# mLSTM heads processed in half-sequence segments, two segments in flight in the program order

## The chip, the cores and the metric

The kernel runs on all 8 cores of one Trainium2 chip. Each core takes one prompt of 2048 tokens and 16 of the 128 decode samples; there is no traffic between cores, and all cores run the same program. The time is device microseconds of the slowest core.

## The reference, cut to what matters

One decoder layer: a normed input is projected once to q, k, v, output gate and gates of four mLSTM heads (width 128 each) and to a short-convolution group; their outputs are concatenated and projected back; a squared-ReLU MLP, a gated side input and a final norm follow. The mLSTM part, per head and chunk of tokens, is

```python
b = jnp.cumsum(fc, axis=1)
dlog = b[:, :, None, :] - b[:, None, :, :] + ic[:, None, :, :]      # causal
m_t = jnp.maximum(m_inter, jnp.max(dlog, axis=2))
scores = jnp.einsum('bthd,bshd->btsh', qc, kc) * jnp.exp(dlog - m_t)
num = einsum(scores, vc) + decay * einsum(qc, C)
den = jnp.sum(scores, axis=2) + decay * einsum(qc, n)
h = num / jnp.maximum(jnp.abs(den), jnp.exp(-m_t))
C_new = cdec * C + einsum(w, kc, vc);  n_new = cdec * n + einsum(w, kc)
```

and then, per head, an RMS norm of h, times a learned scale and sigmoid of the output gate.

## The kernel before, in words

The program is written as lists of instructions, one list for each engine (PE, ACT, DVE, POOL, SP). `S.op(engine, ...)` appends one instruction to the list of its engine and derives the semaphore waits from the names it reads and writes. So the order in which the Python code calls `S.op` is the order in which each engine runs its own list, and an instruction that waits holds up everything behind it on its engine. One rule matters below: a read of a PSUM bank counts as a write of it (lines 75 to 77), so two readers of one bank run one after the other in the order of the code, even on different engines. Banks are handed out in turn by `bank()`, eight in all.

The stages are: norm of x and transposes (hT); gates; convolution; the four mLSTM heads (lines 657 to 825); output projection with the decode samples; MLP; gated side input and output. The head stage starts when the weights of head 0 have landed and ends before the barrier at line 829.

For each head h the code runs, one after the other:

- **kvo projection** (lines 687 to 701). For each of 16 tiles of 128 tokens, eight accumulating matmuls of 384 columns (k, v and gate side by side), then three readers of the bank: ACT copies k (L694), DVE copies v (L697), ACT takes tanh of the gate (L700). After the 16 tiles a group for the samples (L704, L706).
- The weights of the next head are requested on POOL's queue (L654), and the broadcast of the row `g` on SP's (L711).
- **Pass 1 with the feature-major projection** (`pass12`, `fm_proj`, lines 714 to 748). Pass 1 goes over 16 chunks: DVE scales k (L721), PE multiplies by v, ACT copies the product (L728), DVE steps the state `Cst` (L732), ACT stores it as bf16 (L736). `fm_proj` makes q and k in feature-major form, 4 + 4 groups of eight 512-column matmuls, evacuated by ACT (L671) and DVE (L675) in turn. The two generators are advanced alternately: one 512-column group to two steps of pass 1.
- **Pass 2** (lines 750 to 782), 16 chunks, software-pipelined over three steps: scores on PE, `exp` on ACT (L756), causal mask on POOL (L759), product on DVE (L766), two matmuls on PE (L771, L772), scaling on ACT (L777), sum on DVE (L780).
- **Post** (lines 788 to 823), over the whole sequence at once: three small DVE operations, five DVE operations of 2048 elements a partition (L796, L798, L799, L804, L806), a power on POOL (L802) in the middle, 16 transposes on PE (L813), and two evacuations into `mixT` (L817 on ACT, L821 on DVE).

The next head's kvo projection stands behind all of that in PE's list. Nearly all matmuls have the line of the helper, L387.

Of the kernel before, what the change touches and what calls it, by code (L numbers as in the profile page):

```python
# [8 lines left out]
ALU = mybir.AluOpType  # L9
# [4 lines left out]
SEQ = 2048  # L14
NT = 16
# [193 lines left out]
def build(debug=None, stop=None):  # L209
# [31 lines left out]
    with ExitStack() as st:  # L241
# [29 lines left out]
        def done(tag):  # L271
            if stop == tag:
                raise _Stop()

        try:
# [366 lines left out]
            o_ti = A.alloc(2 * 129); tmpi = [A.f32(o_ti + i * 129, [129]) for i in range(2)]
            o_Cs = A.alloc(2 * 129); Cst = [A.f32(o_Cs + i * 129, [129]) for i in range(2)]
            o_Cb = A.alloc(16 * 65); Cb_all = A.bf16(o_Cb, [16, 130])
            o_sm2 = A.alloc(64); hsm = A.f32(o_sm2, [4, 16])
            hmix = og_t
# [10 lines left out]
            load_head_w(0)  # L657
            for h in range(4):
                S.region = 'headp'
                wi = h % 2; wbuf = wbufs[wi]  # L660
                S.op('pool', lambda e: e.memset(v_aug[:, :, 128:130], 1.0), writes=['v_one'])
                done('h%da' % h)
                def fm_proj(h=h, wi=wi, wbuf=wbuf):
                    for jj, dstT, sc in ((0, qT, QSCALE), (1, kT, 1.0)):
                        for tb in range(4):
                            b = bank()
                            mm_group(Pf(b), [(wbuf[:, kc, jj, :], hT[:, kc, tb * 512:(tb + 1) * 512]) for kc in range(8)],
                                     hT_reads(gs=[tb]) + [('wbuf', wi, jj)], b)
                            nm = 'qT' if jj == 0 else 'kT'
                            if tb % 2 == 0:  # L670
                                S.op('act', lambda e, b=b, dstT=dstT, tb=tb, sc=sc: e.activation(  # L671
                                    out=dstT[:, tb * 512:(tb + 1) * 512], in_=Pf(b), func=AF.Copy, scale=sc),
                                    reads=[PSR(b)], writes=[(nm, tb)])
                            else:
                                S.op('dve', lambda e, b=b, dstT=dstT, tb=tb, sc=sc: e.tensor_scalar(  # L675
                                    out=dstT[:, tb * 512:(tb + 1) * 512], in0=Pf(b), scalar1=sc, scalar2=None, op0=ALU.mult),
                                    reads=[PSR(b)], writes=[(nm, tb)])
                            yield
                            yield
# [6 lines left out]
                done('h%db' % h)  # L686
                for t in range(NT):
                    b = bank()
                    mm_group(Pf(b)[:, 0:384], [(hT[:, kc, t * 128:(t + 1) * 128], wbuf[:, kc, 1:4, :]) for kc in range(8)],
                             hT_reads(gs=[t // 4]) + [('wbuf', wi, jj) for jj in (1, 2, 3)], b)  # L690
                    import os
                    VAR = int(os.environ.get('KVAR', '7'))
                    if VAR & 1:
                        S.op('act', lambda e, b=b, t=t: e.activation(out=k_tm[:, t, :], in_=Pf(b)[:, 0:128], func=AF.Copy),  # L694
                             reads=[PSR(b)], writes=[('k_tm', t)])
                    if VAR & 2:
                        S.op('dve', lambda e, b=b, t=t: e.tensor_copy(out=v_aug[:, t, 0:128], in_=Pf(b)[:, 128:256]),  # L697
                             reads=[PSR(b)], writes=[('v_aug', t)])
                    if VAR & 4:
                        S.op('act', lambda e, b=b, t=t: e.activation(out=og_t[:, t, :], in_=Pf(b)[:, 256:384], func=AF.Tanh, scale=0.5),  # L700
                             reads=[PSR(b)], writes=[('og_t', t)])
                done('h%dc' % h)
                b = bank()
                mm_group(Pf(b)[0:NS, 0:512], [(hT[:, kc, SEQ:TC], wbuf[:, kc, 0:4, :]) for kc in range(8)],  # L704
                         hT_reads(gs=[4]) + [('wbuf', wi, jj) for jj in range(4)], b)
                S.op('act', lambda e, b=b, h=h: e.activation(out=zsh_all[0:NS, h, :], in_=Pf(b)[0:NS, 0:512], func=AF.Copy),  # L706
                     reads=[PSR(b)], writes=[('zsh', h)])
                done('h%dproj' % h)
                if h + 1 < 4:
                    load_head_w(h + 1)  # L710
                S.op('sp', lambda e, h=h: e.dma_start(  # L711
                    out=gbc, in_=bass.AP(tensor=gscr_t, offset=h * 128, ap=[[0, 128], [512, 16], [1, 128]])),
                    reads=['gscr'], writes=['gbc'], dma=True)
                def pass12(h=h):
                    S.op('pool', lambda e: e.memset(Cst[0], 0.0), writes=[('Cst', 0)])
                    S.op('pool', lambda e: e.memset(Cb_all[:, 0, :], 0.0), writes=[('Cb', 0)])
                    dcb = {}
                    for i in range(NT + 2):
                        if i < NT:
                            c = i; i3 = c % 2  # L720
                            S.op('dve', lambda e, i3=i3, c=c, h=h: e.tensor_scalar(out=kw[i3], in0=k_tm[:, c, :], scalar1=tokq[:, 1, c, h:h + 1],  # L721
                                                                                   scalar2=None, op0=ALU.mult),
                                 reads=[('k_tm', c), 'tokq'], writes=[('kw', i3)])
                            b3 = bank(); dcb[c] = b3
                            mm_group(Pf(b3)[:, 0:129], [(kw[i3], v_aug[:, c, 0:129])], [('kw', i3), ('v_aug', c), 'v_one'], b3)
                        if 0 <= i - 1 < NT:
                            c = i - 1
                            S.op('act', lambda e, c=c, b3=dcb[c]: e.activation(out=numaug[:, c, :], in_=Pf(b3)[:, 0:129], func=AF.Copy),  # L728
                                 reads=[PSR(dcb[c])], writes=[('numaug', c)])
                        if 0 <= i - 2 < NT:  # L730
                            c = i - 2; j0_ = c % 2; j1_ = (c + 1) % 2
                            S.op('dve', lambda e, j0_=j0_, j1_=j1_, c=c, h=h: e.scalar_tensor_tensor(  # L732
                                out=Cst[j1_], in0=Cst[j0_], scalar=cdec_bc[:, c, h:h + 1], in1=numaug[:, c, :], op0=ALU.mult, op1=ALU.add),
                                reads=[('numaug', c), ('Cst', j0_), 'cdec_bc'], writes=[('Cst', j1_)])
                            if c < NT - 1:
                                S.op('act', lambda e, j1_=j1_, c=c: e.activation(out=Cb_all[:, c + 1, 0:129], in_=Cst[j1_], func=AF.Copy),  # L736
                                     reads=[('Cst', j1_)], writes=[('Cb', c + 1)])
                        yield
# [415 lines left out]
```

How the kernel before makes its waits and increments, by code:

```python
            def body(eng):  # L131
                waited = {}
                def wait(s, key, val):
                    if waited.get(key, 0) >= val:
                        return
                    eng.wait_ge(s, val)
                    waited[key] = val
                for i, rec in enumerate(sched.ops[e]):
                    for d in sorted(rec['deps']):
                        de, di = d
                        if de == 'pe' and e == 'pe':
                            continue
                        prod = sched.ops[de][di]
                        if prod['dma']:
                            wait(dsem[prod['dsem']], ('d', prod['dsem']), prod['dval'])
                        else:
                            wait(sem[de], ('c', de), rank[d])
                    if rec['dma']:
                        k = rec['dsem']
                        if rec['dval'] > 16:
                            wait(dsem[k], ('d', k), rec['dval'] - 16)
                        inst = rec['fn'](eng)
                        inst.then_inc(dsem[k], 16)
                    else:
                        inst = rec['fn'](eng)
                        if (e, i) in needed:
                            inst.then_inc(sem[e], 1)
                if e == final_wait_eng:
                    for k in range(NDMASEM):
                        if sched.dma_cnt[k] > 0:
                            wait(dsem[k], ('d', k), 16 * sched.dma_cnt[k])
```

## Time and profile before

| | us |
|---|---|
| median of 2 runs | 1409.15 (1379.16 and 1439.14) |
| the profiled execution | 1385.41 |
| span of its slowest core, 3 | 1383.7 |
| PE busy in the span | 979.3 (71%) |
| DVE busy | 668.2 (48%) |
| ACT busy | 416.2 (30%) |
| four heads, from their first matmul to the request for the output weights | 228.5 to 552.9 |

A page of the profile lists busy times, a row of engines against time, the chain of work that ended last, and groups of instructions by line. Times within one execution are microseconds from the start of the span. The granted clock of PE is written as a share of 2.4 GHz, so 0.50 is 1.2 GHz and 1.00 is 2.4 GHz; a stretch that holds both shows a mean.

### The profile page before, as it was taken

What the parts mean: (1) busy time and instruction counts of PE and PEld (TensorE: products, weight loads), DVE (VectorE), ACT (ScalarE), POOL (GpSimd) and SP (SyncE); (2) the same over time, 40 slices, a digit from 0 to 9 for tenths busy, and PEclk for the clock granted to TensorE, in tenths of its full rate; (3) what the DMA queues carried; (4) which work ended last, traced back from release to release, by engine and by line L of the source; (5) the groups of instructions that cost most, each with busy time, mean ns of one, the idle gap of its engine ahead of it and who ended that gap; (6) DMA issues with size and microseconds to landing.
All of it is one profiled execution on the core that took longest, in us unless ns stands there. A gap on an engine that the chain in (4) does not pass through costs nothing.

```text
span 1383.7 us, 19267 instructions; the slowest of 8 cores (1367.8 to 1383.7 us)
## 1 busy us (share of the span) xinstructions
PE 979.3 (71%) x5384; PEld 490.1 (35%) x5384; DVE 668.2 (48%) x1339; ACT 416.2 (30%) x962; POOL 110.9 (8%) x165
## 2 busy tenths in 40 slices
PE   0429863829476472387613999999999999981797
PEld 0414332414243231144302444444444444431443
DVE  0416550363634536045523374655647566471497
ACT  6512111434425243011246303021120211207554
POOL 0110001030111102000000000000000000000033
PEclk9859986959678695687755899999999999995699
DMA  8155637034040100613351653321212210000033
GB/s 245 3 36 32 30 25 69 1 24 41 3 61 4 31 3 1 123 49 106 93 114 28 89 84 66 61 51 31 31 31 44 49 31 1 1 1 0 1 123 124
DMA packets 85434, 67.06 MB, mean 48 GB/s; under 512 B 43634, under 2 KB 73090, under 8 KB 84818
## 3 DMA queue, kind: packets, MB, share of 16 engines
q0 software_dynamic: 46096, 28.86, 18.1%
q1 hardware_dynamic: 39234, 36.98, 10.2%
q8 instruction: 46, 0.75, 0.2%
q14 instruction: 58, 0.48, 0.1%
HBM read 81.63 MB, written 13.08 MB: 68 GB/s over the span
## 4 chain that ended last, share of the span: by engine, by line
PE 62%; DMA 12%; DVE 9%; ACT 8%; issue 6%; POOL 1%; SPq 1%; DVEq 0%; ACTq 0%; POOLq 0%
PE psum L387 55%; DMA arena<-w_in 3%; PE psum L353 3%; ACT arena L326 3%; ACT arena L340 2%; DMA arena<-w_out 2%; DMA arena<-wvscr 2%; DMA arena<-xp 1%; DMA arena<-pp 1%; DVE arena L936 1%; ACT arena L934 1%; ACT arena L777 1%; PE psum L893 1%; DMA arena<-sconv 1%; DVE arena L766 1%
## 5 line engine op out<-in xcount | busy, mean ns | idle before, releaser
L387 PE MATMUL psum<-arena 128*128 128x512 bf16 (+5 forms) x4588 | 892.1, 352 | 83.0 <-DMA arena<-w_in 34.1
L387 PEld LDWEIGHTS psum<-arena 128*128 128x128 bf16 (+1 forms) x4588 | 411.6, 100 | 544.6 <-issue 138.6
L1042 DVE TENSOR_TENSOR arena<-arena,psum 128x512 f32<-128x512 f32 (+1 forms) x272 | 185.8, 687 | 45.9 <-PE psum L387 41.9
L1029 ACT ACTIVATE arena<-psum 128x512 f32<-128x512 f32 (+1 forms) x160 | 78.8, 513 | 355.0 <-PE psum L387 355.0
L1031 DVE TENSOR_TENSOR arena<-arena,psum 128x512 bf16<-128x512 f32 (+1 forms) x160 | 90.6, 583 | 129.5 <-ACT arena L1029 129.5
L353 PE MATMUL psum<-arena 128*128 128x128 bf16 x384 | 42.7, 310 | 142.8 <-ACT arena L340 142.8
L353 PEld LDWEIGHTS psum<-arena 128*128 128x128 bf16 x384 | 40.0, 146 | 145.7 <-issue 145.7
L326 ACT ACTIVATE arena<-arena 128x1024 bf16<-128x1024 f32 (+1 forms) x51 | 53.9, 1056 | 48.2 <-SPq L63 37.0
L697 DVE CAST arena<-psum 128x128 bf16<-128x128 f32 x64 | 18.7, 292 | 99.8 <-ACT arena L694 99.8
L813 PE MATMUL psum<-arena 128*128 128x128 bf16 x64 | 7.5, 310 | 70.8 <-DVE arena L806 70.8
L359 DVE TENSOR_SCALAR arena<-psum,arena 128x512 bf16<-128x512 bf16 x48 | 23.2, 484 | 41.1 <-PE psum L353 41.1
L934 ACT ACTIVATE arena<-arena 128x128 f32<-128x128 f32 x64 | 22.8, 395 | 66.7 <-DVE arena L936 65.7
L732 DVE SCALAR_TENSOR_TENSOR arena<-arena 128x129 f32<-128x129 f32 x64 | 22.5, 351 | 39.7 <-ACT arena L728 37.5
L861 DVE TENSOR_TENSOR arena<-arena,psum 128x512 f32<-128x512 f32 (+1 forms) x34 | 22.5, 684 | 38.0 <-PE psum L387 35.8
L363 ACT ACTIVATE arena<-psum,arena 128x512 bf16<-128x512 bf16 x48 | 33.0, 687 | 24.6 <-PE psum L353 24.0
L936 DVE SCALAR_TENSOR_TENSOR arena<-arena 128x128 f32<-128x128 f32 x64 | 20.8, 351 | 40.5 <-DMA arena<-wvscr 32.0
L329 DVE TENSOR_SCALAR arena<-arena 128x17 f32<-128x17 f32 x3 | 0.5, 177 | 82.2 <-ACT arena L326 82.2
L771 PE MATMUL psum<-arena 128*128 128x129 bf16 x64 | 16.9, 264 | 31.1 <-DVE arena L766 29.6
L759 POOL TENSOR_SCALAR_AFFINE_SELECT arena<-arena 128x128 f32<-128x128 f32 x64 | 18.7, 292 | 249.9 <-ACT arena L756 248.8
L694 ACT ACTIVATE arena<-psum 128x128 bf16<-128x128 f32 x64 | 17.8, 278 | 53.1 <-PE psum L387 53.0
L581 DVE TENSOR_TENSOR arena<-arena,psum 128x512 f32<-128x512 f32 x16 | 11.0, 689 | 46.8 <-PE psum L387 46.8
L340 ACT ACTIVATE arena<-arena 128x1024 bf16<-128x1024 f32 (+1 forms) x27 | 29.5, 1137 | 11.0 <-POOL arena L332 11.0
(169 smaller groups left out, 686.0 us busy)
## 6 DMA issues: line engine op xcount, KB each, us to landing
arena<-xp SPq DMA_DIRECT2D x16, 512.0 KB, 12.8
arena<-w_up POOLq DMA_DIRECT2D x8, 1024.0 KB, 9.2
arena<-w_down POOLq DMA_DIRECT2D x8, 1024.0 KB, 8.9
yp<-arena SPq DMA_DIRECT2D x16, 512.0 KB, 2.6
arena<-w_in POOLq DMA_DIRECT2D x28, 256.0 KB, 19.0
arena<-gscr SPq DMA_DIRECT2D x4, 1024.0 KB, 19.0
arena<-wvscr SPq DMA_DIRECT2D x4, 1024.0 KB, 5.0
sCo<-arena SPq DMA_DIRECT2D x4, 1024.0 KB, 5.3
```

The costliest lines, as they stand in the source:

```text
L326: S.op('act', lambda e, t=t, r=r: e.activation(out=junk[0:r, :], in_=x_sb[0:r, t, :], func=AF.Square, accum_out=ss[0:r, t:t + 1]), reads=[ ...
L340: S.op('act', lambda e, t=t, r=r, i=i, buf=buf: e.activation(out=buf[0:r, i, :], in_=x_sb[0:r, t, :], func=AF.Copy, scale=rstd[0:r, t:t + 1]),
L353: inst = e.transpose(out=Pb(b)[:, i * 128:(i + 1) * 128], in_=buf[:, i, kc * 128:(kc + 1) * 128], identity=identb)
L359: S.op('dve', lambda e, b=b, kc=kc, dst=dst: e.tensor_scalar(out=dst, in0=Pb(b)[:, 0:512], scalar1=gcol[:, j, kc:kc + 1], scalar2=None, op ...
L363: S.op('act', lambda e, b=b, kc=kc, dst=dst: e.activation(out=dst, in_=Pb(b)[:, 0:512], func=AF.Copy, scale=gcol[:, j, kc:kc + 1]), reads= ...
L387: inst = e.matmul(out_ap, l, r, start=(i == 0), stop=(i == n - 1))
L732: S.op('dve', lambda e, j0_=j0_, j1_=j1_, c=c, h=h: e.scalar_tensor_tensor(out=Cst[j1_], in0=Cst[j0_], scalar=cdec_bc[:, c, h:h + 1], in1= ...
L934: S.op('act', lambda e, b_=b_, i2=i2: e.activation(out=tmpC[i2], in_=sCh[:, b_, :], func=AF.Copy, scale=dbc[:, b_:b_ + 1]), reads=[SC, ('d ...
L936: S.op('dve', lambda e, b_=b_, i2=i2: e.scalar_tensor_tensor(out=sCh[:, b_, :], in0=wvbc[:, b_, :], scalar=kTs[:, b_:b_ + 1], in1=tmpC[i2] ...
L1029: S.op('act', lambda e, b=b, rt=rt, ncol=ncol: e.activation(out=rt[:, 0:ncol], in_=Pf(b)[:, 0:ncol], func=AF.Relu), reads=[PSR(b)], writes ...
L1031: S.op('dve', lambda e, b=b, rt=rt, ncol=ncol, i2=i2, fc=fc, cs=cs: e.tensor_tensor(out=hid[i2][:, fc, cs], in0=rt[:, 0:ncol], in1=Pf(b)[: ...
L1042: S.op('dve', lambda e, b=b, t=t, r=r, nb=nb: e.tensor_tensor(out=x_sb[0:r, t, nb * 512:(nb + 1) * 512], in0=x_sb[0:r, t, nb * 512:(nb + 1 ...
```

## The change: what it does

Every scratch tile of a head is cut in two halves of 8 chunks each (1024 tokens) and exists twice, so a segment k is half s = k mod 2 of head h = k div 2, and there are eight. `seg_X(k)` issues the projections of a segment (8 kvo tiles, then two q groups and two k groups of 512 columns; for s = 0 also the groups of the samples; last the broadcast of its half of `g`). `seg_Y(k)` issues pass 1 over 8 chunks, pass 2 over 8 chunks and the post operations over 8 chunks. Both are generators that yield after each small piece: 27 pieces of Y; 17 of X for s = 0 and 14 for s = 1. `merge` advances Y(k) by two pieces, then X(k+1) by one, until both are done. The tiles q, k and so on are handled in the same form as before, by the same engines. The order inside X is changed: the kvo tiles come first and the 512-column groups last, so that those are no longer paired with pass 1. `load_head_w` for head 1, 2 and 3 is called ahead of segments 0, 2 and 4.

```diff
+            HC = 8
+            HN = HC * 128
+            qT = [A.bf16(A.alloc(HN // 2), [HN]) for i in range(2)]
...
+            gbc = [A.f32(A.alloc(HC * 128), [HC, 128]) for i in range(2)]
...
+            def seg_X(k):
+                h = k // 2; s_ = k % 2
+                wi = h % 2; wbuf = wbufs[wi]
+                S.op('pool', lambda e: e.memset(v_aug[s_][:, :, 128:130], 1.0), writes=[('v_one', s_)])
+                yield
+                for tl in range(HC):
+                    t = s_ * HC + tl
+                    b = bank()
+                    mm_group(Pf(b)[:, 0:384], [(hT[:, kc, t * 128:(t + 1) * 128], wbuf[:, kc, 1:4, :]) for kc in range(8)],
+                             hT_reads(gs=[t // 4]) + [('wbuf', wi, jj) for jj in (1, 2, 3)], b)
+                    S.op('act', lambda e, b=b, tl=tl: e.activation(out=k_tm[s_][:, tl, :], in_=Pf(b)[:, 0:128], func=AF.Copy),
+                         reads=[PSR(b)], writes=[('k_tm', s_, tl)])
+                    S.op('dve', lambda e, b=b, tl=tl: e.tensor_copy(out=v_aug[s_][:, tl, 0:128], in_=Pf(b)[:, 128:256]),
+                         reads=[PSR(b)], writes=[('v_aug', s_, tl)])
+                    S.op('act', lambda e, b=b, tl=tl: e.activation(out=og_t[s_][:, tl, :], in_=Pf(b)[:, 256:384], func=AF.Tanh, scale=0.5),
+                         reads=[PSR(b)], writes=[('og_t', s_, tl)])
+                    yield
+                for jj, dstT, sc in ((0, qT[s_], QSCALE), (1, kT[s_], 1.0)):
+                    nm = 'qT' if jj == 0 else 'kT'
+                    for tbl in range(2):
...
+                        if tbl == 0:
+                            S.op('act', lambda e, b=b, dstT=dstT, tbl=tbl, sc=sc: e.activation(
...
+                        else:
+                            S.op('dve', lambda e, b=b, dstT=dstT, tbl=tbl, sc=sc: e.tensor_scalar(
...
+                        yield
+                    if s_ == 0:
...
+                S.op('sp', lambda e: e.dma_start(
+                    out=gbc[s_], in_=bass.AP(tensor=gscr_t, offset=h * 128 + s_ * HC * 512, ap=[[0, 128], [512, HC], [1, 128]])),
+                    reads=['gscr'], writes=[('gbc', s_)], dma=True)
+                yield
+
+            def seg_Y(k):
+                h = k // 2; s_ = k % 2
...
+                for i in range(HC + 2):
+                    if i < HC:
+                        cl = i; c = s_ * HC + cl; i3 = cl % 2
+                        S.op('dve', lambda e, i3=i3, cl=cl, c=c: e.tensor_scalar(out=kw[i3], in0=k_tm[s_][:, cl, :], scalar1=tokq[:, 1, c, h:h + 1],
...
+                        mm_group(Pf(b3)[:, 0:129], [(kw[i3], v_aug[s_][:, cl, 0:129])], [('kw', i3), ('v_aug', s_, cl), ('v_one', s_)], b3)
...
+                    yield
...
+                for i in range(HC + 2):
+                    if i < HC:
...
+                        S.op('act', lambda e, i3=i3, cl=cl, c=c: e.activation(out=E[i3], in_=gbc[s_][:, cl, :], func=AF.Exp, scale=-1.0,
...
+                    yield
+                na_r = [('numaug', s_, cl) for cl in range(HC)]
...
+                S.op('dve', lambda e: e.tensor_tensor(out=hmv, in0=hmv, in1=rr.unsqueeze(2).broadcast_to([128, HC, 128]), op=ALU.mult),
+                     reads=na_r + [('rr', s_)], writes=[('hm', s_)])
+                yield
+                S.op('dve', lambda e: e.tensor_tensor(out=sq, in0=hmv, in1=hmv, op=ALU.mult), reads=[('hm', s_)], writes=[('gbc', s_)])
+                yield
...
+                S.op('pe', trh, reads=['identb'] + ogr, writes=[PSR(b)])
...
+            def merge(gy, gx, ny=2, nx=1):
                 alive = True
                 while alive:
                     alive = False
...
+                    for g_, n_ in ((gy, ny), (gx, nx)):
+                        if g_ is None:
+                            continue
+                        for _ in range(n_):
+                            try:
+                                next(g_); alive = True
+                            except StopIteration:
+                                break
+
+            load_head_w(0)
+            for _ in seg_X(0):
+                pass
+            for k in range(8):
+                if k % 2 == 0 and k // 2 + 1 < 4:
+                    load_head_w(k // 2 + 1)
+                merge(seg_Y(k), seg_X(k + 1) if k + 1 < 8 else None)
```

## Rows read from the trace of the kernel before

**Rows 1.** The first line of the page.
```profile
span 1383.7 us, 19267 instructions; the slowest of 8 cores (1367.8 to 1383.7 us)
```

**Rows 2.** By stretch: length, then busy PE, PEld, DVE, ACT, POOL, PE's clock, DMA.
```profile
228.50:310.50 82.00, 51.32 (x297) 26.97 (x298) 36.63 (x94) 32.30 (x104) 11.56 (x24) 0.77 0.22 19
...
471.80:552.90 81.10, 49.06 (x296) 26.03 (x294) 38.38 (x96) 31.78 (x104) 7.56 (x17) 0.79 0.05 7
```

**Rows 3.** The same columns: head 1's kvo, pass 1, pass 2 and post.
```profile
311.00:337.00 26.00, 26.00 (x151) 14.54 (x150) 5.71 (x20) 9.99 (x35) 0.00 (x0) 0.97 0.62 55
337.00:355.00 18.00, 13.36 (x73) 5.81 (x71) 8.76 (x29) 8.22 (x33) 0.00 (x0) 1.00 0.01 2
355.00:372.00 17.00, 7.86 (x57) 4.10 (x57) 10.07 (x38) 11.50 (x36) 4.66 (x16) 0.56 0.03 5
372.00:391.00 19.00, 2.32 (x19) 2.02 (x20) 12.71 (x11) 1.11 (x1) 6.90 (x8) 0.50 0.16 36
```

**Rows 4.** Timeline of head 1's kvo: start, duration, engine, line; one tile, the next tile's start.
```profile
314.29 0.28 ACT L694 ACTIVATE arena<-psum 128x128 bf16<-128x128 f32 x1 [0.26 <-PE psum L387]
314.66 0.29 DVE L697 CAST arena<-psum 128x128 bf16<-128x128 f32 x1 [1.01 <-ACT arena L694]
315.05 0.28 ACT L700 ACTIVATE arena<-psum 128x128 bf16<-128x128 f32 x1 [0.49 <-DVE arena L697]
315.59 0.28 ACT L694 ACTIVATE arena<-psum 128x128 bf16<-128x128 f32 x1 [0.26 <-PE psum L387]
```

**Rows 5.** Timeline of head 1's pass 1, around an evacuation by DVE.
```profile
343.44 0.69 DVE L675 TENSOR_SCALAR arena<-psum 128x512 bf16<-128x512 f32 x1 [0.56 <-PE psum L387]
344.05 0.24 DVE L721 TENSOR_SCALAR arena<-arena 128x128 bf16<-128x128 bf16 x1
344.21 0.35 DVE L732 SCALAR_TENSOR_TENSOR arena<-arena 128x129 f32<-128x129 f32 x1
344.47 0.25 DVE L721 TENSOR_SCALAR arena<-arena 128x128 bf16<-128x128 bf16 x1
344.87 0.29 PE L387 MATMUL psum<-arena 128*128 128x129 bf16 x2 [0.21 <-DVE arena L721]
```

**Rows 6.** The chain of waits in time order: the first chunk of head 1's pass 2.
```profile
356.37 0.40 ACT arena L756
...
357.29 0.30 DVE arena L766
```

**Rows 7.** Timeline of head 1's post.
```profile
375.34 2.29 DVE L798 TENSOR_TENSOR arena<-arena 128x2048 f32<-128x2048 f32 x1 [0.17 <-DVE arena L796]
377.74 2.29 DVE L799 TENSOR_REDUCE arena<-arena 128x16 f32<-128x2048 f32 x1
380.51 2.94 POOL L802 TENSOR_TENSOR arena<-arena 128x16 f32<-128x16 f32 x1 [10.61 <-DVE arena L800]
388.68 1.86 PE L813 MATMUL psum<-arena 128*128 128x128 bf16 x16 [17.71 <-DVE arena L806]
```

**Rows 8.** Single lines over the span, as minimum, median and maximum ns.
```profile
L591 DVE SCALAR_TENSOR_TENSOR arena<-arena x32: 751/753/754, 109.1 to 197.5; 128x512 f32<-128x512 f32 x32
...
L910 POOL TENSOR_TENSOR arena<-arena x4: 538/548/570, 600.0 to 689.7; 16x1 f32<-16x1 f32 x4
...
L700 ACT ACT_TABLE_LOAD  x1: 1283/1283/1283, 232.2 to 232.2; - x1
```

**Rows 9.** Clock by short stretches: a head's first microseconds, and a wait in the MLP.
```profile
310.00:312.00 2.00, 2.00 (x11) 1.16 (x10) 0.75 (x1) 0.95 (x1) 0.00 (x0) 0.50 0.81 46
312.00:314.00 2.00, 2.00 (x12) 1.11 (x11) 0.29 (x1) 0.53 (x2) 0.00 (x0) 0.86 0.61 53
...
838.00:840.00 2.00, 0.15 (x3) 0.18 (x4) 0.00 (x0) 0.82 (x2) 0.00 (x0) 1.00 0.21 48
```

**Rows 10.** DMA issues of the page: times issued, size, median us to landing.
```profile
arena<-w_in POOLq DMA_DIRECT2D x28, 256.0 KB, 19.0
arena<-gscr SPq DMA_DIRECT2D x4, 1024.0 KB, 19.0
```

More of the change, by code:

```diff
@@ L655, in load_head_w @@
                          writes=[('wbuf', wi_, jj)], dma=True)
-            load_head_w(0)
-            for h in range(4):
-                S.region = 'headp'
+            def seg_X(k):
+                h = k // 2; s_ = k % 2
                 wi = h % 2; wbuf = wbufs[wi]
[L661 to L679, printed above, removed]
@@ L685, in fm_proj @@
                              reads=[PSR(b)], writes=[('qTs', h) if jj == 0 else ('kTs', h)])
-                done('h%db' % h)
-                for t in range(NT):
+                        yield
+                if s_ == 0:
                     b = bank()
[L689 to L701, printed above, removed]
@@ L702, in build @@
-                done('h%dc' % h)
-                b = bank()
[L704 to L738, printed above, removed]
@@ L740, in build @@
-                g1 = pass12(); g2 = fm_proj()
+                    mm_group(Pf(b)[0:NS, 0:512], [(hT[:, kc, SEQ:TC], wbuf[:, kc, 0:4, :]) for kc in range(8)],
+                             hT_reads(gs=[4]) + [('wbuf', wi, jj) for jj in range(4)], b)
+                    S.op('act', lambda e, b=b: e.activation(out=zsh_all[0:NS, h, :], in_=Pf(b)[0:NS, 0:512], func=AF.Copy),
+                         reads=[PSR(b)], writes=[('zsh', h)])
+                    yield
+                S.op('sp', lambda e: e.dma_start(
+                    out=gbc[s_], in_=bass.AP(tensor=gscr_t, offset=h * 128 + s_ * HC * 512, ap=[[0, 128], [512, HC], [1, 128]])),
+                    reads=['gscr'], writes=[('gbc', s_)], dma=True)
@@ L783, in build @@
-                jf = NT % 2
-                S.op('sp', lambda e, h=h, jf=jf: e.dma_start(out=pC[h], in_=Cst[jf][:, 0:128]), reads=[('Cst', jf)], dma=True)
-                S.op('sp', lambda e, h=h, jf=jf: e.dma_start(out=pn[h].rearrange("(p o) -> p o", o=1), in_=Cst[jf][:, 128:129]),
-                     reads=[('Cst', jf)], dma=True)
-                done('h%dchunk' % h)
-                na_r = [('numaug', c) for c in range(NT)]
-                dn = hsm[:, 0, :]; rr = hsm[:, 1, :]; ss2 = hsm[:, 2, :]; rs = hsm[:, 3, :]
@@ L802, in build @@
-                S.op('pool', lambda e: e.tensor_tensor(out=rs, in0=ss2, in1=mhalf[:, 0:16], op=ALU.pow), reads=['ss2b', 'mhalf'], writes=['rs'])
-                S.op('dve', lambda e: e.tensor_scalar(out=rs, in0=rs, scalar1=0.5, scalar2=None, op0=ALU.mult), reads=['rs'], writes=['rsb'])
-                S.op('dve', lambda e: e.tensor_tensor(out=hmv, in0=hmv, in1=rs.unsqueeze(2).broadcast_to([128, 16, 128]), op=ALU.mult),
-                     reads=['hm', 'rsb'], writes=['hmn'])
-                S.op('dve', lambda e: e.scalar_tensor_tensor(out=hmix, in0=og_t, scalar=1.0, in1=hmv, op0=ALU.add, op1=ALU.mult),
-                     reads=['hmn'] + [('og_t', t) for t in range(NT)], writes=[('og_t', t) for t in range(NT)])
```

196 lines of the change are left out of this document (115 added, 81 removed).

## The prediction

> **What bounds the kernel now.** The span is 1383.7 us [rows 1] and the profiled execution 1385.41, 6.25 above the faster and 53.7 below the slower of the two runs shown; its own time is the base of every sum here, not the median of 1409.15. I read the chain of waits first: in the heads it is PE on L387, broken by four long walks through post. Then the busy times by stretch. The heads take 324.4 us, four alike of 80 to 82 (the first and the last of the four stand in [rows 2]), and in a head of 81 us PE is busy 49 to 51, DVE 37 to 38, ACT 32: no engine is the bound, the order is. By stage [rows 3]: kvo keeps PE full for 26 us; pass 1, paired with the 512-column groups, keeps it 74% busy; pass 2 46%, at a clock of 0.56; post 2.3 of 19 us. So some 17 us a head in post and half of pass 2 are there to be filled, about 100 us over four heads. The question is whether the new order fills them, since each engine runs its list strictly in the order in which `merge` wrote it. For that I read the timelines: what one instruction waits for.
>
> **The new order.** A round is two pieces of Y and then one of X. Round 0 has two steps of pass 1 and no matmuls of X. Rounds 1 to 8 carry the eight kvo tiles: 1 to 3 beside steps of pass 1 (round 4 has only its tail, without matmuls), 5 to 8 beside pass 2. Rounds 9 on carry the 512-column groups beside the end of pass 2 and post. PE's list in a pass 2 round reads: scores, L771 and L772, scores, L771 and L772, kvo tile. PE can't start the tile before the products of this round, and those stand, on ACT and DVE, behind the evacuation of the last tile. This is the wait that the change adds; behind it on PE queue the tile and, through the tile's evacuation, the next round.
>
> **One kvo tile** takes 1.30 us (L694 at 314.29 and again at 315.59), and its readers go one after the other: L697 0.37 after L694, L700 0.39 after that [rows 4]. With about 0.10 from PE's end to L694 (the distance from L694's end to L697), DVE starts on v 0.47 and ACT on the gate 0.86 after the tile's end.
>
> **A pass 1 round.** Behind v on DVE come L721, L732, L721, with starts 0.2, 0.16 and 0.26 apart, and PE starts 0.40 after the second L721 [rows 5]: 0.47 + 0.2 + 0.16 + 0.26 + 0.40 = 1.5, and 0.06 more until the tile. PE stalls 1.56, and the round takes 2.86. Before, the like wait behind an evacuation by DVE (L675 at 343.44, second matmul at 344.87 [rows 5]) cost 1.43, and only at every second group.
>
> **A pass 2 round.** ACT starts `exp` behind the gate, some 0.2 later (an estimate; 0.28, the gate's whole duration, at most): 1.06. From `exp` to the product is 0.92 [rows 6], from a product to PE 0.40 as for L721 [rows 5], the matmuls 0.2: a stall of 2.6, and 3.9 with the tile. The trace of before has no such round. Its bounds: 0 if everything runs ahead, and 3.3 if the sum of the chunk ahead (L777, L780) delays the product too. I take 2.6, because the chain is fixed by the lists and each link has its row. Before, a tile of 1.30 and two chunks at 17/16 us [rows 3] came to 3.4: interleaved they take longer than one after the other.
>
> **Post of a segment.** Half the elements: an estimate from 0.75 at 512 columns and 2.29 at 2048 gives 1.27 at 1024 [rows 7, 8], with 0.1 between. The power on POOL takes 2.94 at 16 columns and 0.55 at one: 1.66 at 8 [rows 7, 8]. In DVE's list the evacuation of the second q group stands between L796 and L798. With the last kvo tile's end as 0, the q groups start at 1.3 and 3.0 (512 columns: 1.30 x 512/384 = 1.73), so that evacuation, 0.69 [rows 5], ends at 5.5; L796 is done by then. L798 and L799 take 2.7, small operations 0.4, the power 1.7, small ones 0.4, L804 and L806 2.7; transposes from 13.45 to 14.4 (half of 1.86 [rows 7]). In these 14.4 us PE does four 512-column groups, 6.9; that is what the change hides.
>
> **Sum.** From the transposes of one segment to those of the next: 2.2 until the first tile (the evacuation of the transposes on ACT stands ahead of the first L728, on whose result L732 and, behind it, L721 wait), stalls 2 x 1.56 and 4 x 2.6, tiles 8 x 1.30, post 14.4: 40.5 us. Seven merged segments: 283.5. In the three odd ones X is longer, and a k group (still at half clock, 3.5) and the groups of the samples (2.1) come behind the transposes: 17. Ahead, X(0) alone: 8 x 1.30 + 4 x 1.73 + 2.5 for two tiles at half clock + 2.8 for the samples = 22.6, and 1.5 to the first tile. Behind, Y(7) alone: pass 1 5 (ten steps of 0.42 between two L721 [rows 5], and its lead), pass 2 8.5, post 12 without the q group: 25.5. Together 350 against 324.4: 26 more, at full clock.
>
> **The clock.** At 1.2 GHz a tile costs 2.56, 1.26 more. A head of before starts at 0.50 and has a mean of 0.86 in its next 2 us, after PE had stood nearly idle through post [rows 3, 9]. Now PE has little but eight transposes from the last k group (8.2) to the next first tile (16.6), so the odd segments start at 0.50; four tiles each until it rises: 3 x 4 x 1.26 = 15. The even ones start right behind the k and sample groups. The other 44 tiles: 0 if all are at full clock, 55 if all at half. For the first, PE stood nearly still for 2 us in the MLP at 1.00 [rows 9], and pass 1 held 1.00; for the second, pass 2 at 0.56 [rows 3]. The stalls of 2.6 hold matmuls in their midst, which is nearer to the first two rows; I take a fifth, 11. Sum 26 + 15 + 11 = 52, and 1385 + 52 = **1437 us**.
>
> The Trainium skill (TensorE: Matmul & The Clock Gate, section A second HAM failure mode: psum-queue depth-cycling) says that a PE which idles briefly between matmul groups, often enough, has its clock swing between the two levels. The trace shows short gaps both at 1.00 and at 0.56 [rows 3], so it doesn't decide. By that rule half of the 56 tiles would run at 1.2 GHz, 35 in place of 26, and the sum would be 1446.
>
> **Costed at nothing.** The requests for weights move on POOL ahead of a segment's memsets; they land in 19 us [rows 10], and are first read a segment later, 40 us on. If late, each us is a us of PE. The broadcasts stand on SP behind `pC` and `pn`, which wait for the end of pass 1 of the odd segments; the whole one took 19 us [rows 10], each is half of it, and it is first read in pass 2 of the segment after, some 30 us on. Tanh and `exp` now alternate on ACT: before, with four turns between 16 of the one and 16 of the other, L700 has one table load in the span [rows 8], so no reload is paid. X(0)'s weights, the barriers and all behind the heads are unchanged.
>
> **Rivals.** *Half clock throughout*: each segment keeps the level at which it starts, and the even ones lose it in pass 2. For it pass 2 at 0.56, against it the row of the MLP. 26 + 56 x 1.26 = 97: 1482.
> *Full clock throughout*: the starts too, for it pass 1's 1.00. 26: 1411, within 2%.
> *The order does overlap*, and the kernel is faster: `exp` and the mask of a round are done before its tile ends, so the chain runs under the tile. Then a round costs the larger of the tile's 1.30 and ACT's work (four of about 0.28 and the tile's two readers, 1.7): 8 x 1.6 = 13 for the 24 above, 77 less over seven segments; 1385 + 26 - 77 = 1334. It decides where the mean stall of the six stalled rounds is under 1.0 (52/7 = 7.4 less of 13.5, from 2.25), and is more than 2% under 0.4. For it: the engines have room, DVE 38 and ACT 32 of 81 us [rows 2]. Against: ACT's list has L694 and L700 of the last tile ahead of `exp`.
> *Nothing changes*, because what post hides the stalls take: that is the second case.
>
> **Chances.** My case, 1415 to 1460: 0.56. Half clock: 0.18. Full clock: 0.14. Overlap: 0.08. Slower for a reason not seen: 0.04. A measurement here tells about 2% from no change, so faster ends at 1358 and slower begins at 1413: faster 0.08, same 0.14, slower 0.78. The range 1400 to 1482 leaves out the overlap and the worst of the half clock; the likeliest case alone has 1415 to 1460.
>
> **What would show it.** Tiles in pass 2 rounds 3.9 apart, with L771 ahead of each waiting for the product and the product for POOL; in pass 1 rounds 2.9 apart; v on DVE waiting for k on ACT as before; a hole of some 5 us on PE ahead of the transposes; about 375 us for the heads; a clock of 0.50 where odd segments start. I'd be wrong if kvo tiles follow each other at 1.3 to 1.7, if the clock is not what the clock part says, or if a wait for weights or broadcasts shows.

## The result, and the profile of the changed kernel

The change makes the kernel slower: the ratio of its time to that of the kernel before is **1.0575, 95% interval 1.05 to 1.065**. The median of its 11 runs is 1479.5 us (1451.9 to 1597.3), against 1388.9 (1376.1 to 1486.8) of before in 10 runs. Some runs of either kernel are disturbed and longer on one half of the chip; ratios here leave these out, medians don't. The forecast was 1437, slower, with a range of 1400 to 1482. The profiled execution took 1466.07 us. The first line of its page answers to [rows 1]:

```profile
span 1464.5 us, 19259 instructions; the slowest of 8 cores (1439.8 to 1464.5 us)
```

The time is lost in the heads. Below are stretches of core 5, the slowest, with the columns of [rows 2]: X(0) alone; the first three merged segments, each of the last two from the transposes of one segment to those of the next; and Y(7) with the way to the request for the output weights.

```profile
228.50:252.00 23.50, 22.26 (x124) 11.37 (x122) 5.11 (x16) 8.56 (x26) 0.00 (x0) 0.90 0.36 33
252.00:297.50 45.50, 27.45 (x126) 12.80 (x126) 16.99 (x46) 12.95 (x47) 4.07 (x10) 0.78 0.00 1
297.50:349.10 51.60, 31.18 (x136) 14.23 (x136) 18.56 (x52) 14.66 (x51) 7.00 (x13) 0.67 0.22 18
349.10:400.40 51.30, 31.27 (x161) 15.15 (x162) 19.80 (x54) 14.54 (x52) 4.96 (x14) 0.86 0.27 26
...
608.70:637.00 28.30, 7.77 (x48) 4.31 (x48) 16.91 (x44) 9.97 (x32) 3.97 (x9) 0.50 0.02 3
```

The heads take 408.5 us (228.5 to 637.0) where they took 324.4, and two segments, one head, about 103 where a head took 81 to 82 [rows 2]. DVE has the work it had, 38 us in the two rows from 297.5 to 400.4, and ACT a little less, 29. PE has more busy time, 62 in place of 49 to 51, because more of its matmuls ran at half clock.

One segment by stage, with the same columns: pass 1, pass 2 and post of Y(2), then the first tiles of X(4) behind Y(3)'s start.

```profile
353.00:366.00 13.00, 9.19 (x60) 4.64 (x57) 5.10 (x19) 5.62 (x23) 0.00 (x0) 1.00 0.76 73
366.00:388.00 22.00, 11.04 (x53) 5.28 (x52) 5.58 (x20) 7.02 (x27) 2.33 (x8) 0.77 0.01 2
388.00:401.10 13.10, 7.89 (x42) 3.80 (x42) 9.06 (x17) 1.90 (x5) 1.74 (x2) 0.98 0.00 0
400.40:407.00 6.60, 4.63 (x20) 2.02 (x20) 1.90 (x8) 2.51 (x7) 0.00 (x0) 0.51 0.00 0
```

Before, 16 chunks of pass 2 with nothing beside them took 17 us [rows 3]. Here 8 chunks and four tiles take 22, at a clock between the levels. The last row is the start of an odd segment, at half clock.

A pass 2 round in the timeline (start, duration, engine, line; the first line is the first product of pass 2 in this segment). L669 reads k of a tile, L671 v, L673 the gate; L752 is `exp`, L755 the mask, L762 the product, L767 the matmul that waits for it, and the tile of the next round stands behind the second L767.

```profile
369.77 0.22 PE L767 MATMUL psum<-arena 128*128 128x129 bf16 x1 [3.72 <-DVE arena L762]
...
376.85 0.28 ACT L669 ACTIVATE arena<-psum 128x128 bf16<-128x128 f32 x1 [1.97 <-PE psum L387]
377.23 0.29 DVE L671 CAST arena<-psum 128x128 bf16<-128x128 f32 x1 [1.96 <-ACT arena L669]
...
377.62 0.28 ACT L673 ACTIVATE arena<-psum 128x128 bf16<-128x128 f32 x1 [0.49 <-DVE arena L671]
377.79 0.39 ACT L752 ACTIVATE arena<-arena 128x128 f32<-128x128 f32 x1
...
377.97 0.22 PE L767 MATMUL psum<-arena 128*128 128x129 bf16 x1 [1.16 <-DVE arena L762]
...
378.31 0.29 POOL L755 TENSOR_SCALAR_AFFINE_SELECT arena<-arena 128x128 f32<-128x128 f32 x1 [3.27 <-ACT arena L752]
...
378.54 0.29 DVE L776 TENSOR_TENSOR arena<-arena,psum 128x129 f32<-128x129 f32 x1 [0.72 <-ACT arena L773]
...
378.86 0.29 DVE L762 TENSOR_TENSOR arena<-arena,psum 128x128 bf16<-128x128 f32 x1
...
379.29 0.22 PE L767 MATMUL psum<-arena 128*128 128x129 bf16 x1 [0.98 <-DVE arena L762]
...
379.40 2.18 PE L387 MATMUL psum<-arena 128*128 128x384 bf16 x9
```

This is the chain of the prediction, link by link: the three readers 0.38 and 0.39 apart [rows 4], `exp` 0.17 behind the gate, the product 1.07 after `exp`, the matmul 0.43 after the product, then the tile. Meanwhile PE has only three short matmuls (from 377.97, the products of the chunk ahead and the next scores) and waits 1.16 and 0.98 us. This round and its two neighbours as stretches, from one L669 to the next:

```profile
372.75:376.85 4.10, 1.96 (x15) 1.11 (x14) 1.30 (x5) 1.65 (x6) 0.58 (x2) 0.94 0.00 0
376.85:381.57 4.72, 2.62 (x14) 1.31 (x14) 1.39 (x5) 1.65 (x6) 0.58 (x2) 0.85 0.02 5
381.57:387.04 5.47, 3.42 (x14) 1.51 (x13) 1.40 (x5) 1.65 (x7) 0.58 (x2) 0.51 0.00 0
```

4.10 at nearly full clock, 5.47 at half: nearly all of the difference, 1.37, is the tile's. The first wait of pass 2 in a segment is longer than the others, 3.72 at 369.77. Where PE and its nearest suppliers waited between 225 and 640 us (who, for whom, us in all, times, longest):

```profile
...
DVE arena L671 <- ACT arena L669: 171.1, 61, 29.4
...
PE psum L767 <- DVE arena L762: 75.4, 60, 3.7
...
PE psum L815 <- DVE arena L808: 50.7, 8, 11.0
```

PE waits for the product at nearly each of the 64 chunks, v on DVE for k on ACT at nearly each tile, and the transposes for the end of post. No wait for weights (but the first) or for broadcasts appears among the large ones; the broadcasts, now half as large, land in 8.1 us:

```profile
arena<-w_in POOLq DMA_DIRECT2D x28, 256.0 KB, 16.9
arena<-gscr SPq DMA_DIRECT2D x8, 512.0 KB, 8.1
```

### The profile page after: what moved, and what is told of

Its sections match the earlier page's. It is cut to its first block, busy times and chain, and to the rows that moved or that the text cites. A ratio compares the mean times of both kernels' runs of the same rounds, so it can differ in the third digit from the quotient of the medians.

```text
span 1464.5 us, 19259 instructions; the slowest of 8 cores (1439.8 to 1464.5 us)
## 1 busy us (share of the span) xinstructions
PE 1025.2 (70%) x5384; PEld 498.5 (34%) x5384; DVE 673.7 (46%) x1379; ACT 410.7 (28%) x962; POOL 112.3 (8%) x173
## 4 chain that ended last, share of the span: by engine, by line
PE 61%; DVE 10%; ACT 9%; DMA 9%; issue 8%; POOL 2%; SPq 1%; DVEq 1%; ACTq 0%; POOLq 0%
PE psum L387 56%; PE psum L353 3%; ACT arena L326 3%; DMA arena<-w_in 2%; ACT arena L340 2%; DMA arena<-w_out 2%; DMA arena<-wvscr 1%; DMA arena<-xp 1%; ACT arena L669 1%; DVE arena L671 1%; ACT arena L955 1%; DVE arena L762 1%; DVE arena L882 1%; DVE arena L957 1%; DMA arena<-pp 1%
## 5 line engine op out<-in xcount | busy, mean ns | idle before, releaser
L387 PE MATMUL psum<-arena 128*128 128x512 bf16 (+4 forms) x4588 | 943.2, 364 | 98.2 <-DMA arena<-w_in 35.2
L387 PEld LDWEIGHTS psum<-arena 128*128 128x128 bf16 (+1 forms) x4588 | 423.9, 102 | 588.7 <-issue 202.1
L1050 ACT ACTIVATE arena<-psum 128x512 f32<-128x512 f32 (+1 forms) x160 | 78.8, 513 | 356.7 <-PE psum L387 355.0
L671 DVE CAST arena<-psum 128x128 bf16<-128x128 f32 x64 | 18.7, 292 | 171.1 <-ACT arena L669 171.1
L353 PEld LDWEIGHTS psum<-arena 128*128 128x128 bf16 x384 | 38.7, 145 | 146.4 <-issue 146.4
L767 PE MATMUL psum<-arena 128*128 128x129 bf16 x64 | 15.7, 246 | 76.4 <-DVE arena L762 75.4
L669 ACT ACTIVATE arena<-psum 128x128 bf16<-128x128 f32 x64 | 17.7, 276 | 144.5 <-PE psum L387 144.3
L955 ACT ACTIVATE arena<-arena 128x128 f32<-128x128 f32 x64 | 24.1, 398 | 65.3 <-DVE arena L957 62.9
L755 POOL TENSOR_SCALAR_AFFINE_SELECT arena<-arena 128x128 f32<-128x128 f32 x64 | 18.6, 292 | 277.5 <-ACT arena L752 275.7
L767 PEld LDWEIGHTS psum<-arena 128*128 128x128 bf16 x64 | 6.4, 100 | 96.1 <-issue 96.0
L1094 ACT ACTIVATE arena<-psum 128x512 f32<-128x512 f32 (+1 forms) x34 | 20.3, 597 | 41.4 <-PE psum L387 41.4
## 6 DMA issues: line engine op xcount, KB each, us to landing
arena<-xp SPq DMA_DIRECT2D x16, 512.0 KB, 13.4
```

The costliest lines, as they stand in the source:

```text
L353: inst = e.transpose(out=Pb(b)[:, i * 128:(i + 1) * 128], in_=buf[:, i, kc * 128:(kc + 1) * 128], identity=identb)
L387: inst = e.matmul(out_ap, l, r, start=(i == 0), stop=(i == n - 1))
L671: S.op('dve', lambda e, b=b, tl=tl: e.tensor_copy(out=v_aug[s_][:, tl, 0:128], in_=Pf(b)[:, 128:256]), reads=[PSR(b)], writes=[('v_aug', s ...
L955: S.op('act', lambda e, b_=b_, i2=i2: e.activation(out=tmpC[i2], in_=sCh[:, b_, :], func=AF.Copy, scale=dbc[:, b_:b_ + 1]), reads=[SC, ('d ...
L1050: S.op('act', lambda e, b=b, rt=rt, ncol=ncol: e.activation(out=rt[:, 0:ncol], in_=Pf(b)[:, 0:ncol], func=AF.Relu), reads=[PSR(b)], writes ...
```

## The experiments

All are edits of the changed kernel. Theory A is the prediction's: the lists put the readers of a tile, and behind them the next chunk's chain, between one tile and the next, so PE waits each round; the clock comes on top. The rivals are named at each. The ratio is always to the kernel before.

### Readers one piece later

```diff
                 for tl in range(HC):
+                    if pend is not None:
+                        evac(*pend)      # L669, L671, L673 of the tile before
                     b = bank()
                     mm_group(...)
-                    (the three readers of this tile)
+                    pend = (b, tl)
                     yield
+                evac(*pend)
```

> The three readers of a kvo tile are issued one piece of X later, behind the two steps of Y of the next round, instead of right behind the tile's matmuls; nothing else moves. Theory A (the order of the lists: exp and the products of a round stand behind the readers of the last tile): exp, mask and product run under the tile, so rounds beside pass 2 fall from 4.1 to 5.5 us to 2.0 to 2.8, rounds beside pass 1 from 3.1 to about 2.2, PE is denser and its clock stays at 1.00 there; about 14 us less in each of seven segments, some 95 in all: 1465 becomes about 1370. Theory B (halving the sequence costs it: fill and drain of the pipelines twice, small operations twice): the rounds hardly change, 1455 to 1470.

Measured (this run is e1): ratio **0.9804 (0.9765 to 0.9843)**, median 1355.2 us. One pass 2 round (L758 is `exp`, L665 k, L669 the gate, by this kernel's lines), and four stretches: pass 1, pass 2 and post of the segment, and two rounds from that pass 2:

```profile
339.92 1.52 PE L387 MATMUL psum<-arena 128*128 128x384 bf16 x9
...
340.47 0.28 ACT L669 ACTIVATE arena<-psum 128x128 bf16<-128x128 f32 x1 [0.52 <-DVE arena L667]
340.64 0.39 ACT L758 ACTIVATE arena<-arena 128x128 f32<-128x128 f32 x1
...
341.92 0.27 ACT L665 ACTIVATE arena<-psum 128x128 bf16<-128x128 f32 x1
...
342.25 1.46 PE L387 MATMUL psum<-arena 128*128 128x384 bf16 x8
```
```profile
325.00:333.00 8.00, 6.08 (x39) 3.44 (x38) 3.49 (x14) 4.82 (x22) 0.00 (x0) 1.00 0.82 79
333.00:344.00 11.00, 8.72 (x56) 5.24 (x57) 4.99 (x19) 5.96 (x23) 2.33 (x8) 0.84 0.01 3
344.00:356.00 12.00, 6.95 (x35) 3.09 (x33) 8.46 (x14) 1.93 (x5) 1.74 (x2) 0.97 0.00 0
...
339.70:344.19 4.49, 3.85 (x29) 2.46 (x30) 2.39 (x9) 2.70 (x11) 0.58 (x2) 1.00 0.02 5
```

`exp` at 340.64 now runs under the tile that started at 339.92; the next tile follows 2.33 later, not 4.1, and two rounds in 4.49 have the clock at 1.00. Pass 2 as a whole is at 0.84; its first two tiles still run partly at half clock. Over the seven merged segments the gaps between tiles (from one tile's start to the next, less the tile) add up to 43 us on core 7, where they were 109 on core 5 of the change, and half clock makes the tiles 8 us longer, where it was 33. The same work, with three instructions a tile moved by one piece in the lists, is 7% faster than the change. It came out under the 1370 of theory A and far from the rival's 1455 to 1470. So the order of the lists is what turned the change into a loss; the halved scratch and DMAs, which this kernel keeps, don't stand in the way of a gain.

### Matmuls that nobody reads

```diff
                         b2 = bank(); pvb[cl] = b2
+                        # six matmuls of 127 columns into unused columns of b2, ahead of L767
...
```

> Six matmuls of 127 columns that nobody reads go into PE's list ahead of each pair L767, L768, into a free part of the same bank; they need no result of the step, so they run while PE would wait for the product. The order and every wait stay. Theory A with the clock as second term: beside pass 2 the clock stays at 1.00 and all rounds take about 4.1 to 4.3 us instead of 4.1 to 5.5, the last k and q groups run at full clock, so the transposes come 13.4 us after the last tile's first reader instead of up to 15.9; 3 rounds x 1.3 + 1.5 in each of seven segments, about 35 us less: 1430. If the clock is only a follower of the waits and costs nothing: 1465, or up to 10 more for the added matmuls. Theory B: no change either.

Measured (e2): ratio **1.0455 (1.0395 to 1.0516)**, median 1452.1, span 1440.2. The start of k's reader in two rounds that follow each other, and a stretch around them:

```profile
376.01 0.28 ACT L669 ACTIVATE arena<-psum 128x128 bf16<-128x128 f32 x1 [3.34 <-PE psum L387]
...
380.12 0.28 ACT L669 ACTIVATE arena<-psum 128x128 bf16<-128x128 f32 x1 [1.97 <-PE psum L387]
```
```profile
376.00:386.00 10.00, 6.50 (x63) 4.45 (x61) 3.66 (x13) 4.39 (x16) 1.17 (x4) 0.98 0.01 2
```

The round keeps its 4.11, since the filler runs in the wait, but at 0.98 where the like rounds of the change fell to 0.51. Counting a tile as at half clock where the mean granted clock over its matmuls is under 0.80, 12 to 15 of the 56 merged tiles on a core are, where 26 to 31 are in the change; those left are the first of odd segments and the first or second beside pass 2. The transposes come 13.4 to 13.5 us after the last tile in all seven segments of core 3. The ratio falls by 1.2 points, 17 us, though the ends of the two intervals still overlap; the profiled spans differ by 24 us (1464.5 to 1440.2). So the clock is a second term, and what the filler takes back of it is small beside the 112 us of span that e1 takes off (1464.5 to 1352.1). With 1430 I had expected more of it.

### One segment after the other

```diff
-                merge(seg_Y(k), seg_X(k + 1) if k + 1 < 8 else None)
+                for _ in seg_Y(k): pass
+                if k + 1 < 8:
+                    for _ in seg_X(k + 1): pass
```

> No interleaving: all of Y(k), then all of X(k+1), with the same halves, tiles and operations. Theory A: Y alone takes 24.9 us (as the last segment does now) and X alone about 22.8 plus 2 of cold start, 48 to 50 a segment against 52 now: the interleaving as it is written costs more than it hides, 1435 to 1455. If the interleaving hides what it was written for (the rival: post under the 512-column groups and pass 1 and 2 beside the tiles), taking it away costs 10 to 15 a segment: 1535 to 1570. Theory B alone says the same as the rival for the interleaving, and that the halves cost 80 us by themselves.

Measured (e3): ratio **1.0381 (1.0316 to 1.0447)**, median 1438.2, as theory A had it. Without any interleaving the change is about 2% faster than with it: the merged order costs more than it hides. It is still slower than before, which shows that the other edits have a price too: two halves have two starts and two posts, and the 512-column groups no longer run beside pass 1. How these two share it was not tried.

### X only beside post, and X everywhere but beside pass 2

```diff
 e4_post_only:
+                gy = seg_Y(k)
+                for _ in range(2 * (HC + 2)): next(gy)        # pass 1 and pass 2 alone
+                merge(gy, seg_X(k + 1) if k + 1 < 8 else None, ny=1, nx=3)
 e9_none_in_pass2:
...
+                for i in range(HC + 2):                        # pass 1 as in the change
+                    next(gy)
+                    if gx is not None and i % 2 == 1: next(gx)
+                for _ in range(HC + 2): next(gy)               # pass 2 alone
+                merge(gy, gx, ny=1, nx=2)
```

> Y's passes 1 and 2 run with nothing of X between them; X(k+1) is issued beside the post pieces only, three pieces of X to one of Y. Theory A: tiles no longer stand in a chain with exp and products; passes 1 and 2 take 14 us as in the last segment, post hides under X's 22 to 24 us of nearly full PE at a clock of 1.00: 37 to 39 a segment against 52, some 90 us less: 1370 to 1380. Theory B: a gain of 20 at most, since the halves stay.

> The changed kernel with its own readers, X beside pass 1 as it was, none beside pass 2, two X pieces to each post piece. If the stalls of pass 2 are what costs (2.6 a round, and the clock that falls there): four rounds that took 19.9 us become pass 2 alone, 9, and four tiles beside post, which is then set by its chain of 13.4: about 36 us a segment as in e4_post_only, 1365 to 1385 us. If the stalls of pass 1 cost as much as those of pass 2, half of what e4 gained is left out: about 1415 us.

Measured: e4 **0.9842 (0.9744 to 0.9939)**, median 1364.1; e9 **1.0062 (1.0029 to 1.0094)**, median 1393.8. One segment each, from transposes to transposes: the first row is of e4, the second of e9.

```profile
413.10:449.50 36.40, 25.82 (x135) 13.40 (x136) 19.47 (x55) 15.39 (x51) 4.12 (x10) 0.81 0.32 31
```
```profile
332.80:373.90 41.10, 26.38 (x135) 13.43 (x137) 19.58 (x55) 14.61 (x50) 4.57 (x14) 0.83 0.35 30
```

e4 is a little under its 1370 to 1380. Neither delays a reader, and both take the tiles out of pass 2. That alone gives 5.1 points of the 7.3 between the change and e4; the rest, 2.2, goes when pass 1 is left alone too (e4 also puts three pieces of X, not two, to a piece of post). So some 70% of what interleaving lost was lost beside pass 2, 60 to 80% by e4's interval alone. The sum of the prediction had 4 x 2.6 of stalls there to 2 x 1.56 in pass 1, 77%. For e9 itself 1365 to 1385 was expected, 1415 by the rival; 1394 lies between, nearer to the first. Pass 2 alone came as put: PE has 8.2 to 9.5 us from the end of the last tile of pass 1 to the start of the first behind pass 2. The miss is behind it: from there to the transposes take 17.4 to 18.7 us where 13.4 was put, and some 2 of these are the first two tiles, which start at half clock. So post is worth filling, as the prediction said, and pass 2 isn't, in this order of readers.

### The readers in another order

```diff
                     k on ACT (L669)
-                    v on DVE (L671)
                     gate on ACT (L673, now L671)
+                    v on DVE (now L673)
```

> A tile's readers in the order k (ACT), gate (ACT), v (DVE) in place of k, v, gate. If pass 2 waits along ACT's list (the gate of the last tile stands ahead of the next exp), exp of the next round can start about 0.4 us sooner after the tile's end (no turn to DVE and back): a full pass 2 round at full clock 4.1 -> 3.7 us, while pass 1, which waits for v on DVE, goes from 3.1 to about 3.4 us. About 1470 in all. If pass 2's rounds wait for something else (POOL's or the sum's), they stay at 4.1.

Measured (e5), in one run, so without an interval: 1432.4 us beside 1390.1 of before, less than any of the 11 runs of the change and than the 1470 expected; span 1430.5. Two k readers and what lies between, and the stretch:

```profile
368.68 0.28 ACT L669 ACTIVATE arena<-psum 128x128 bf16<-128x128 f32 x1 [1.48 <-PE psum L387]
369.04 0.28 ACT L671 ACTIVATE arena<-psum 128x128 bf16<-128x128 f32 x1
369.22 0.39 ACT L752 ACTIVATE arena<-arena 128x128 f32<-128x128 f32 x1
...
372.39 0.28 ACT L669 ACTIVATE arena<-psum 128x128 bf16<-128x128 f32 x1 [1.48 <-PE psum L387]
```
```profile
368.68:372.39 3.71, 1.90 (x13) 1.01 (x13) 1.40 (x5) 1.84 (x6) 0.59 (x2) 1.00 0.00 0
```

`exp` starts 0.54 after k in place of 0.94, and the round is 3.71 in place of 4.10: the chain through the gate on ACT is what PE waits for. Pass 1 rounds go to 3.46, as expected. By those two the sum moves by little: four rounds 0.4 shorter, two 0.37 longer, 0.86 a segment, 6 us in all. The span fell by 34. Most of the rest goes with the clock: the rounds of 3.71 mostly ran at 1.00, and 8 to 18 of the 56 merged tiles were at half clock where 26 to 31 were. On the slowest core that makes the tiles 13 us shorter (half clock costs them 21, not 33), and the seven stretches from the last tile to the transposes 9.5 shorter. That a shorter stall keeps the clock is what these two traces show side by side; no run here varies the stall alone in small steps.

### A better schedule

With delayed readers, tiles beside pass 2 cost PE little, and pass 1, 5 us alone by the prediction, is short. So I left pass 1 alone, put five tiles beside pass 2 and the rest beside post (e7), then moved the two evacuations of 512-column groups from DVE to ACT (e8), then v of tiles 4 to 7 from DVE to ACT (e10).

```diff
 e7 (with the delayed readers above):
...
+                for _ in range(HC + 2): next(gy)
+                if gx is not None: next(gx)
+                for i in range(HC + 2):
+                    next(gy)
+                    if gx is not None and i % 2 == 1: next(gx)
+                merge(gy, gx, ny=1, nx=2)
 e8:
-                        if tbl == 0:
+                        if tbl < 2:                # L684's form for all four groups
 e10:
-                    S.op('dve', ... v_aug[s_][:, tl, 0:128] ...)
+                    S.op('dve' if tl < HC // 2 else 'act', ...)
```

> Readers one X piece later, as in e1_evac_later, and another schedule: no X beside pass 1, one tile to two steps of pass 2 (5 tiles), two X pieces to each post piece. Pass 1 alone 5 us, five rounds of 2.35, post about 12 with three tiles and four groups (10.8 us of PE), 2 to the next segment: 31 us a segment against 36 in e1, 7 x 5 = 35 less: about 1320 us. Rival: pass 1 alone leaves PE with so little to do that pass 2 starts at 0.50, and its tiles cost 1.26 more each: 5 x 7 x 1.0 = 35 back, 1355 as e1.

> e7 with all four 512-column groups evacuated by ACT, none by DVE. If DVE's list is what sets post (two evacuations of 0.69 stand between its large operations), 1.4 us a segment less, 10 in all: about 1310. If PE or ACT sets it, the same as e7.

> e8_e7_groups_on_act with v of tiles 4 to 7 copied by ACT in place of DVE. If DVE's copies, each behind its tile, are what still holds post's operations on DVE back (L799 to L802 stand 2.6 us apart where 1.2 is their work), post ends some 2 us sooner, until PE's 14.5 us of matmuls end it: 7 x 2 = 14 less, about 1323. If PE sets it, as e8 (1337).

Measured: e7 **0.979 (0.9663 to 0.9917)**, median 1361.9; e8 **0.9645 (0.9589 to 0.9701)**, 1336.8; e10 **0.9614 (0.9591 to 0.9636)**, 1330.9. e7 missed its 1320 and is no faster than e1: segments took about 35, not 31. From the last tile's k to the transposes it still takes 10.5 to 11.2, since post on DVE waits behind evacuations. Two large operations of post in e8 (L799, L802), the like two in e10 (L803, L806), and a segment of e10 with its post:

```profile
375.21 1.22 DVE L799 TENSOR_TENSOR arena<-arena 128x1024 f32<-128x1024 f32 x1
...
377.60 0.29 DVE L667 CAST arena<-psum 128x128 bf16<-128x128 f32 x1 [0.98 <-ACT arena L665]
377.81 1.21 DVE L802 TENSOR_TENSOR arena<-arena 128x1024 f32<-128x1024 f32 x1
```
```profile
337.47 1.23 DVE L803 TENSOR_TENSOR arena<-arena 128x1024 f32<-128x1024 f32 x1
...
338.87 1.23 DVE L806 TENSOR_TENSOR arena<-arena 128x1024 f32<-128x1024 f32 x1 [0.17 <-DVE arena L803]
...
316.20:347.50 31.30, 24.20 (x137) 13.14 (x137) 17.66 (x49) 16.52 (x56) 4.07 (x10) 0.84 0.48 42
...
336.00:347.50 11.50, 11.50 (x62) 5.88 (x60) 7.82 (x14) 5.55 (x18) 1.74 (x2) 1.00 0.00 0
```

In e8 a copy of v (L667), which waits for its tile, stands between the two, 2.60 apart; in e10 they are 1.40 apart. Post is now 11.5 us with PE busy in all of them, a segment 31.3 to 33.0, and e10 is 3.9% faster than the kernel before and some 9% faster than the change. The step from e8 to e10 was smaller than the 14 us expected, 6 by the medians, and the two intervals overlap. The traces show why: from the last tile's end to the transposes are 8.4 and 9.05 us in turn in e8, and 6.74 and 9.05 in e10. Only four of the seven segments gained; in the other three PE also has the groups of the samples, and its own matmuls set the end.

## Why the prediction was right, and where it was off

The direction and the mechanism came as forecast. The size did less well: 1.0575 times the base of 1385.4 is 1465, inside the range, but 28 above the forecast, above the likeliest case of 1415 to 1460, and nearer to the 1482 of the half clock throughout. It is inside because the range reached up to that rival.

- **The order as the bound: right.** Each link of the pass 2 chain stands in the timeline where the sum put it: tile's end to `exp` 1.04 (the 0.10 of the prediction until k's reader, and 0.94 from there to 377.79; predicted 1.06), product to PE 0.43 (0.40). `exp` to the product was 1.07 where [rows 6] gave 0.92. The 0.15 is a part of the upper bound that I named and didn't take: the sum of the chunk ahead, L776 at 378.54, is on DVE when the mask is done. A full-clock round takes 4.10 where 3.9 was predicted, a pass 1 round 3.09 where 2.86 was. e1, e4 and e9 show that these waits, more than the halving, are the loss.
- **Post: right.** From the last tile's end to the transposes the sum said 13.45. In the segment shown, with its post at 0.98, k of the last tile is read at 387.04 and the transposes start where these rows of the changed kernel's timeline have them:

```profile
395.63 1.67 POOL L801 TENSOR_TENSOR arena<-arena 128x8 f32<-128x8 f32 x1 [11.76 <-DVE arena L799]
...
400.16 0.68 DVE L688 TENSOR_SCALAR arena<-psum 128x512 bf16<-128x512 f32 x1
...
400.39 0.86 PE L815 MATMUL psum<-arena 128*128 128x128 bf16 x8 [5.05 <-DVE arena L808]
```

  That is 13.35 after the read. The power takes 1.67 (1.66 from [rows 7, 8]) and the hole on PE ahead of the transposes 5.05. The estimates between sizes held.
- **The ends: right.** X(0) took 23.5, against 24.1; Y(7) 24.9 to its transposes (608.7 to 633.6), against 25.5 with them. From there to the request for the output weights (637.0) are 3.4 more, of which the sum had only the transposes.
- **The clock: mis-sized.** This is the step that failed. The starts of odd segments are at 0.51, as predicted, but for two tiles, not four: on core 5 six tiles at half clock over the three, 8 us in place of 15. Of the other 44 tiles I took a fifth of 55 us, 11, and it is 26 on core 5: 25 tiles are at half clock, wholly or in part, 0.3 to 1.3 us longer each, all of them among the four tiles beside pass 2. I had not counted the two q groups behind them, which also ran at half clock in five of the seven segments. From the last tile's end to the transposes, in a segment with such q groups and in one without:

```profile
281.54:297.46 15.92, 9.73 (x34) 3.91 (x35) 8.91 (x16) 2.38 (x6) 1.74 (x2) 0.71 0.00 0
386.94:400.39 13.45, 7.18 (x35) 3.21 (x35) 8.92 (x16) 2.38 (x6) 1.74 (x2) 1.00 0.00 0
```

  Over the seven segments that is 12 us. Together 45 where the sum had 26. That is 19 of the 32 us by which the heads (408.5) exceed the 376 of the prediction. Longer stalls make 15: 15.6 us a segment on core 5 where the sum had 13.5, since a stall beside pass 1 is 1.8 for 1.56, one within pass 2 is 2.8 for 2.6, and the first of pass 2, put at 2.6 like the rest, 2.7 to 4.1. The other terms together come out a little under. The mistake was the choice of the nearest row. I held the stalls of 2.6 to be like the MLP's wait at 1.00 [rows 9]; the row of the same stage, pass 2 at 0.56 [rows 3], was the better guide.
- **The Trainium skill's rule** (TensorE: Matmul & The Clock Gate, section A second HAM failure mode: psum-queue depth-cycling) was read as half of the 56 tiles at the low clock; the section names no share, and the half was my reading of it. The trace agrees: 26 to 31 of 56, by core. On core 5 they lose 33 us, where that reading had 35. The sum by it was 1446, still short by the q groups and the longer stalls.
- **The rivals.** Half clock throughout (1482) was too dark: rounds of 4.10 do run at full clock, until it falls. The overlap, under which `exp` is done before its tile ends, did not happen with this order, and does in e1, whose rounds of 2.2 to 2.3 are longer than the 1.6 worked out for it.
- **Costed at nothing: held.** No wait for weights or broadcasts shows; the broadcasts land in 8.1 us, and L673 has one table load in the span, as L700 had.

## What to carry to other kernels

Where each engine runs a list in order, interleaving two streams pays only if an instruction that ends a wait doesn't stand, in any engine's list, behind one that waits for the other stream's latest result. So place the readers of a bank one piece behind its matmuls, and look at what shares their list (here `exp` behind the gate). Put the filling work where a stage truly leaves the engine idle (post), and keep waiting instructions out of the list of the engine that sets that stage. Price stalls twice, as time and as clock, and take the clock from the row of the same stage.

## What the runs showed of the hardware that I had not expected

The clock moved the time more than the chain in e5: 0.4 us less in a round of 4.1, and pass 2 mostly stayed at 1.00, 34 us of span for a change of the lists worth about 6. Half clock at the end of pass 2 also goes on into the stage behind: in the five segments where the q groups of post ran at it, the transposes came 2.0 to 2.6 us later.
